# One DMA queue for the lead's table stores, earlier value loads, and six gather rows moved from the tail into the lead

**Profiler page.** How to read it: one execution, slowest core, us unless ns; L and a number is a source line. 1 busy time by engine, 2 the same in 40 slices (tenths; PEclk the granted TensorE clock), 3 DMA queues, 4 the chain that set the end, 5 groups by cost and what they waited for, 6 DMA issues and landing times.

```text
span 1636.0 us, 23154 instructions
## 1 busy us (share of the span) xinstructions
PE 1542.3 (94%) x8354; PEld 1290.1 (79%) x8354; DVE 1396.3 (85%) x2992; ACT 603.8 (37%) x971; POOL 503.6 (31%) x424
## 2 busy tenths in 40 slices
PE   2999988969999999999999999999999999999996
PEld 2454554448889999999988899998999999888884
DVE  5867766648999976899699999999999999999997
ACT  1101423242245565544333333333333333344443
POOL 2000000014301020022255556555555555433330
PEclk8899798979999999999999999999999999999998
DMA  9473112033236466788999999999999999999993
GB/s 353 179 252 132 44 58 97 1 103 104 78 101 216 150 211 206 238 261 291 346 411 410 386 409 394 408 405 384 409 410 398 402 394 390 381 401 404 393 391 118
DMA packets 173425, 454.65 MB, mean 278 GB/s; under 512 B 13768, under 2 KB 72256, under 8 KB 171264
## 3 DMA queue, kind: packets, MB, share of 16 engines
q1 hardware_dynamic: 105088, 225.55, 37.9%
q0 software_dynamic: 59152, 216.07, 34.0%
q10 hardware_dynamic: 9072, 11.56, 2.0%
HBM read 420.58 MB, written 32.24 MB: 277 GB/s over the span
## 4 chain that ended last, share of the span: by engine, by line
PE 64%; DVE 5%; DMA 1%; ACT 1%; issue 0%; DVEq 0%; ACTq 0%
PE peer_psum L1558 16%; PE peer_psum L1562 8%; PE peer_psum L1618 7%; PE peer_psum L1629 7%; PE peer_psum L1625 7%; PE peer_psum L1605 4%; PE peer_psum L1622 4%; PE peer_psum L1631 4%; PE peer_psum L1570 3%; PE peer_psum L1543 2%; DVE s_all L1738 2%; PE peer_psum L1551 1%; DVE s_all L1734 1%; DMA gelu_table<-s_all 1%; DVE hT L1698 1%; DVE lo_slots L1745 1%
## 5 line engine op out<-in xcount | busy, mean ns | idle before, releaser
L1558 PE MATMUL peer_psum<-hH,hi_slots 128*128 128x320 f32 x1024 | 307.2, 314 | 6.5 <-DVE lo_slots L1842 2.5
L1558 PE MATMUL peer_psum<-hL,hi_slots 128*128 128x320 f32 x1024 | 302.1, 309 | 0.0
L1434 POOL DMA_INDIRECT hT<-in_peer_u,eidx x128 | 153.0, 1195 | 304.3 <-DVE dots L1698 261.3
L1470 ACT ACTIVATE hi_slots<-s_all 128x1024 fp32r<-128x1024 f32 x128 | 136.0, 1062 | 194.3 <-PE peer_psum L1631 194.3
L1558 PEld LDWEIGHTS peer_psum<-hH,hi_slots 128*128 128x128 f32 x1024 | 192.3, 188 | 12.2 <-issue 6.5
L1434 POOL DMA_INDIRECT hT<-in_peer_v,eidx x128 | 142.8, 1116 | 180.0 <-DVE s_all L1707 166.9
L1558 PEld LDWEIGHTS peer_psum<-hL,hi_slots 128*128 128x128 f32 x1024 | 192.5, 188 | 2.4
L1562 PE MATMUL peer_psum<-hH,lo_slots 128*128 128x320 f32 x1024 | 171.1, 309 | 0.0
L1835 DVE TENSOR_TENSOR lo_slots<-s_all,hi_slots 128x1024 fp32r<-128x1024 f32 x128 | 156.3, 1221 | 15.6 <-ACT hi_slots L1470 15.6
L1707 DVE SCALAR_TENSOR_TENSOR s_all<-hT,coef,s_all 128x1024 f32<-128x1024 f32 x126 | 161.1, 1279 | 2.9 <-DMA hT<-in_peer_v,eidx 2.4
L1562 PEld LDWEIGHTS peer_psum<-hH,lo_slots 128*128 128x128 f32 x1024 | 156.9, 188 | 3.4
(11 more groups left out here) (305 smaller groups left out, 2992.1 us busy)
## 6 DMA issues: line engine op xcount, KB each, us to landing
ring<-in_peer_u SPq DMA_DIRECT2D x128, 512.0 KB, 7.6
s_all<-in_peer_v SPq DMA_DIRECT2D x128, 512.0 KB, 7.0
gate_table<-stage SPq DMA_DIRECT2D x16, 1280.0 KB, 7.1
stage<-gate_table SPq DMA_DIRECT2D x16, 1280.0 KB, 11.1
x_sb<-in_w_mod POOLq DMA_DIRECT2D x7, 2048.0 KB, 8.8
slab<-in_w_mod SPq DMA_DIRECT2D x5, 2048.0 KB, 15.1
gelu_table<-s_all ACTq DMA_DIRECT2D x56, 160.0 KB, 3.8
s_in<-gelu_table SPq DMA_DIRECT2D x56, 160.0 KB, 7.6
```

Source lines behind the costliest of these rows:

```text
L1434: pool.indirect_dma_start(rows_of(j), None, A[table][0], bass.IndirectOffsetOnAxis(eidx[:, k:k + 1], 0)).then_inc(rows_in[j % RG], 16)
L1470: func(H[:, slot_of(w), :], vb[:, w % RING, :], ACT.Copy).then_inc(v_hi, 1)
L1558: mm(ps[:, bank, 0:TD], H[:, b, c * P:(c + 1) * P], h[:, c, T0:T], start=(c == 0 and h is hH), stop=False)
```

**Timings so far.**

- median of 3 runs: 1637.62 us (1636.27 to 1638.08)
- the profiled execution, and its span: 1638.08 us, 1636.0 us
- PE busy: 1542.3 us (94%)
- DVE busy: 1396.3 us (85%)
- ACT busy: 603.8 us (37%)
- POOL busy: 503.6 us (31%)
- mean DMA rate: 278 GB/s
- loads of u and v, each: 128 of 512 KB, 7.6 and 7.0 us to landing (median)
- table stores (`gelu_table`): 56 of 160 KB, 3.8 us to landing (median)

**Computes.**

```python
q = (ht @ w_q).reshape(T, PEER_HEADS, 2, PEER_HALF)
s1 = jnp.einsum('thd,hkd->thk', q[:, :, 0], keys1).astype(jnp.float32)
s2 = jnp.einsum('thd,hkd->thk', q[:, :, 1], keys2).astype(jnp.float32)
v1, i1 = lax.top_k(s1, PEER_TOPK)
v2, i2 = lax.top_k(s2, PEER_TOPK)
...
top, pos = lax.top_k(cand, PEER_TOPK)
eidx = jnp.take_along_axis(cidx, pos, axis=-1)
gate = jax.nn.softmax(top, axis=-1)
ug = u[eidx]
act = jax.nn.gelu(jnp.einsum('thkd,td->thk', ug, ht).astype(jnp.float32), approximate=False) * gate
vg = v[eidx]
return jnp.einsum('thk,thkd->td', act.astype(ht.dtype), vg)
```

**Modification.** SyncE, no longer ScalarE, issues the table store of each lead turn, in order with its other transfers. The first four value blocks are all loaded at turn `G_END + 2` = 52, right behind the gate load, instead of one each from turn 54 on. The lead takes 40 gathered rows instead of 34 (26 instead of 20 after the last selection, spread over turns 40 to 55 instead of 40 to 51), and the tail 62 instead of 68; turns 56 to 127 keep 282.

```diff
--- before.py
+++ after.py
@@ -69,7 +69,7 @@
 G_END = LEAD - 6
 LESS = 40
 DVE_BEHIND = 11.0
-ROWS_LEAD, ROWS_TAIL = (14, 20), 68
+ROWS_LEAD, ROWS_TAIL = (14, 26), 62
 NF = NBLK - LEAD
 END = LEAD + 2 + NBLK
 ORDER = list(range(LEAD, NBLK)) + list(range(LEAD))
@@ -106,7 +106,7 @@
 
     n = dict.fromkeys(range(END), 0)
     n |= spread(ROWS_LEAD[0], range(SEL_AT[0] + 2, SEL_AT[3] + 1))
-    n |= spread(ROWS_LEAD[1], range(SEL_AT[3] + 1, G_END + 2))
+    n |= spread(ROWS_LEAD[1], range(SEL_AT[3] + 1, LEAD))
     n |= spread(NROWS - sum(ROWS_LEAD) - ROWS_TAIL, range(LEAD, NBLK))
     n |= spread(ROWS_TAIL, range(NBLK, END - 1))
     return n
@@ -1375,6 +1375,8 @@
             for it in range(LEAD):
                 sp.wait_ge(u_turned, it + 1)
                 load_u(it + RING)
+                sp.wait_ge(s_ready, it + 1)
+                sp.dma_start(S_dram[it], act_out[:, it % 2, :]).then_inc(s_stored[it % 2], 16)
                 for m in STEPS[it]:
                     if m % (TB // GT) == TB // GT - 1:
                         q = m // (TB // GT)
@@ -1385,12 +1387,10 @@
                     for i in range(2):
                         sp.wait_ge(g_stored[i], 16 * (NTB // 2))
                     load_g(0)
-                if it >= LEAD - 2:
                     sp.wait_ge(g_full, GSTEPS)
-                    load_v(it - LEAD + 2)
-
-            for w in range(2, RING):
-                load_v(w)
+                    for w in range(RING):
+                        load_v(w)
+
             load_g(1)
             for i in range(2):
                 sp.wait_ge(s_stored[i], 16 * (LEAD // 2))
@@ -1484,8 +1484,6 @@
                         func(top[:, t, :, :], top[:, t, :, :], ACT.Exp).then_inc(gate_exp, 1)
                 for m in STEPS[it]:
                     stage_gates(m)
-                act.wait_ge(s_ready, it + 1)
-                act.dma_start(S_dram[it], act_out[:, it % 2, :]).then_inc(s_stored[it % 2], 16)
             for n in range(LEAD, END):
                 w = n - LEAD - 1
                 if LEAD < n <= NBLK:
```

**After the run.** The edit cost 0.95% of the run time.

The changed kernel is slower: median 1652.94 us of 6 runs against 1636.33 us of 6 runs of the kernel before on the same chip, ratio 1.0095, 95% interval 1.0077 to 1.0113 (the quotient of these two medians is 1.0102, inside it). Its runs lie between 1646.18 and 1657.12, those of the kernel before between 1635.94 and 1638.08; in the later runs the kernel before spread from 1631 to 1649 us too, so the width isn't held to be an effect of the change. The profiled execution took 1656.48 us and has a span of 1654.6 us, 18.6 more than before.

A forecast was written before the change was run, and what follows sets the result against it. With TensorE busy throughout the tail's window, the end was held to move only through the lead stage: -1.1 us from rows plus 3 us lost by the late store gave +1.9, 1639.5 us, range 1634.5 to 1645.0.

The forecast's parts named there:

- The tail that loses six rows cannot pay: Tail: TensorE is busy for all 100 us of its window, a row's 1.28 us of VectorE hides behind matmuls; no gain.
- The lead ends 1.1 us sooner: Lead, turns 40 to 50: 17 rows instead of 18 on the chain of waits, at 1.13 us each; about 1.1 us won.
- the seven rows of turns 52 to 55: End of lead: some seven 512 KB gathers, 3.6 MB over about 18 us, where GpSimd idled, taking some 190 GB/s.
- The store of turn 53 lands near 820 us, which loses 3 us: End of lead: the table store, behind loads on one queue, lands near 820 instead of 816.5 us; 3 us lost.
- The drain: SyncE's queue ahead of turn 53's store: from 802 us, the 3.8 MB need about 18 us.
- The counted 3.8 MB: Ahead of turn 53's store: a 1,280 KB gate load, four 512 KB value loads and one 512 KB expert load.
- The strongest way to the other side: End of lead: store served soon enough, gap closes, -1.1 - 1.6 gives 1634.9 us; faster had chance 0.16.

**Why the prediction was wrong.**

The prediction gave 1639.5 us, with a range to 1645.0, and a share of 0.32 to a slowdown above 0.2%. Measured were 1652.94 us, ratio 1.0095 (1.0077 to 1.0113), against 1636.33 us for the kernel before. The forecast was the sum of 1.1 us won by the moved rows and 3 us lost by the late store; measured by themselves, the rows lost 7.0 us and the store behind the value loads 6.9.

**The main cause.** From 800 us on, the DMA engines of the kernel before already move about 400 GB/s without a pause. The change loses time there in two ways, and they add up. First, six more gathered rows, 3.1 MB, have to come in before streaming gets going: moved alone, they made the kernel 0.38% slower (1.0016 to 1.0060), and from turn 51 to turn 60 that kernel moved 3.13 MB more in 7.0 us more, at 408 GB/s against 403. Second, the table store stands in one queue behind four value loads issued early: those two parts together without the rows made it 0.31% slower (1.0011 to 1.0051), with 6.9 us lost in the same turns and the store of turn 53 landing in 13.4 us. Only some 1.3 of these 6.9 us are bytes (0.51 MB at 403 GB/s); the rest is a lower rate, 366 GB/s: while engines waited for the store, GpSimd issued no gather for 24.7 us, and from 826 to 850 us the DMA engines moved only 324 GB/s. The store moved alone and the value loads moved alone made no measurable difference (1.0005 and 0.9998). All three parts lost 14.6 us there, where 7.0 and 6.9 make 13.9.

**"The tail that loses six rows cannot pay" was right.** In the window from 1400 to 1500 us TensorE was busy for 100.0 us before and after, and VectorE went from 91.9 to 90.6. With the rows moved alone, that kernel was 8.2 us behind at turn 127 and 8.2 us behind at its end: six rows fewer in the tail won nothing.

**"The lead ends 1.1 us sooner" was wrong, and this is the step that failed by most.** The sum had the moved rows as a gain of 1.1 us; moved alone they lost 7.0. The gain first. The rows of turns 40 to 50 were counted as 17 against 18. But the row that is saved in turn 50 comes behind that turn's gate steps, the last for which TensorE waits on VectorE. Ahead of them stand 16 rows in both kernels. All four traces of kernels with the moved rows show it: the gelu of turn 50 starts 1.1 us earlier relative to those of its neighbours, and that of turn 51 no longer does. Then the loss: the prediction counted the seven rows of turns 52 to 55 only as competition for the store's queue, not as bytes that somebody must wait for. With the rows moved alone, all stores were on ScalarE's queue, and still VectorE waited 8.4 us for rows in four of the six buffers, against 0.6 before.

**"The store of turn 53 lands near 820 us, which loses 3 us" had the right mechanism and the wrong size, and is the second step that failed.** The store behind the value loads, without the rows, lost 6.9 us. In the changed kernel the store landed at 832.0 us, 20.7 us after its issue, and the gelu that waited for it started 15.5 us later than before. Two terms of that estimate were off. The drain was started at 802 us, but the gate load was issued at 807.3: the profiled execution was itself 3.2 us later there, and the other 2.3 us come from the store of turn 52, which stands ahead of it and waits for its own gelu. And the drain was taken as 3.8 MB in 18 us, when by the time the store was in, 24.7 us later, its queue had moved 5.76 MB. The counted 3.8 MB left out the load of 512 KB and the 160 KB store that were issued just before and the 160 KB store itself; with these it is 4.8 MB. The other 1.0 MB is what was under way from earlier or was issued behind it, and the trace doesn't say in which parts. Without the moved rows its queue moved 5.91 MB in the 17.8 us from the gate load's issue to the store's landing, so there too it was the bytes that were counted too low. The rates were about right: 5.76 MB in 24.7 us are 233 GB/s where 213 were assumed, and the gathers had 180 GB/s where 190 were (3.6 MB in 18 us would be 200).

**Giving the store back its own queue gave back half.** With rows and value loads kept and the stores on ScalarE's queue again, the store of turn 53 was in after 7.6 us instead of 20.7, and 7.4 of the 14.6 us came back; the kernel was 0.53% slower than the one before (1.0032 to 1.0074). The 7.2 us that stayed are as much as the rows lose alone, with 25.58 MB at 409 GB/s. The wait that is seen there is the expert load of turn 57, which took 20.1 us and held TensorE for 4.2.

**What the sum left out** is the clock: TensorE's granted clock fell to 0.50 during the stop of 14.3 us, stood at 0.50 from 832 to 836 us and at 0.59 from 844 to 848. The first sixteen matmuls after the stop took 4.02 us where they had 2.58, and from the gelu of turn 55 to that of turn 57 another 2.4 us went.

**The strongest way to the other side** was that the store would be served soon enough, for 1634.9 us. With the store moved alone, and so without the value loads ahead of it, it was: it landed in 8.3 us. Even then the time was only unchanged (1.0005).

**What stays open.** Each loss by turn is read from one profile, and between turns 60 and 127 such differences drift by up to 3 us, in either direction. The value loads alone lost 2.8 us in that profile, which the times (0.9998) don't show. That waiting engines are what lowers the DMA rate is read from the traces and wasn't tested by a run of its own. The two causes as measured in time make 0.69% of the 0.95%, within intervals of 0.2% each. 1.5 us between turns 0 and 8 of the changed kernel are a stop of ScalarE (4.8 us, ending at 508.5) that the profile puts down to none of the core's engines; none of the traces of the six other kernels has it, so it isn't held to be an effect of the change. Another place for the four value loads, all four behind the last table store, wasn't tried.

**What to carry to other kernels.**

Where the DMA engines are full, price a move of transfers in bytes over the measured rate, whoever issues them and whoever is idle: six rows of 512 KB at 408 GB/s cost 7 us at the front of a full stretch, and brought nothing at the tail, where TensorE was the limit. A small transfer that another engine waits for should not stand in order behind bulk that isn't needed yet: list what is ahead of it in its queue, from the time when the queue's own waits let it be issued. When a fix of the wait on the chain gives only part of the time back, compare the bytes and the rate of the stretch: if more bytes go through at the full rate, the next wait that is seen is only where they are paid.

**What the runs showed of the hardware.**

The queues of SyncE and of the gathers each moved 1.64 MB from 818 to 826 us, an even share of 410 GB/s. The Trainium skill, page "DMA: Bandwidth & Descriptors", says in its section "Issuing engines are not separate DMA queues" that transfers of different engines run on the same 16 DMA engines and interleave. The runs agree: with the rows moved, the stretch ran at 409 GB/s with the stores on ScalarE's queue and at 407 with them on SyncE's. They add what the choice of queue does change: with its own queue the 160 KB store landed in 7.6 us, in SyncE's in 20.7, each behind or beside the same gate and value loads at about 410 GB/s.

TensorE's clock stood at 1.00, that is 2.4 GHz, from 822 to 823 us of its stop of 14.3 us, and at 0.50, 1.2 GHz, from 824 to 825 and until 836. It was back at 1.00 from 838 to 843, fell again to 0.59 in the window from 844 to 848, after another 2.1 us of idle time, and was at 1.00 from 848 on. Shorter stops were followed by the lower clock as well: with the store and the value loads changed and the rows left, TensorE waited 7.4 us, and its next sixteen matmuls took 4.61 us instead of 2.58.
